# Spreading a chunk's decays once for full-width offset products, moving the clearing stores to another queue, and reordering a state-space scan, its output projection and the experts' ends

**Trace summary.** The page is one execution under the profiler, slowest core; times in us unless marked ns, Lnnn a source line. Parts: engine busy times, 40 slices in busy tenths (PEclk is TensorE's granted clock), DMA queues, the critical chain, the costliest instruction groups (busy, mean ns, idle before and its releaser), DMA issues.

```text
span 1621.2 us, 22157 instructions
## 1 busy us (share of the span) xinstructions
PE 1570.1 (97%) x8631; PEld 1331.7 (82%) x8631; DVE 1281.6 (79%) x1059; ACT 967.3 (60%) x821; POOL 54.8 (3%) x43
## 2 busy tenths in 40 slices
PE   9989999999989899999999999999999999999996
PEld 7888599998989777788888878888878888888885
DVE  6776545557667587988888888888888889888996
ACT  4414244443434552777777777777767777777773
POOL 3000000002000010100000000000000000000100
PEclk9999999999999999999999999999999999999998
DMA  9150365554543506899999999999999999999991
GB/s 322 61 197 1 128 191 185 194 184 139 173 145 142 196 27 236 308 394 394 395 390 388 381 370 367 384 377 394 376 377 367 386 374 386 387 382 378 393 397 68
DMA packets 221758, 459.39 MB, mean 283 GB/s; under 512 B 7684, under 2 KB 64736, under 8 KB 221664
## 3 DMA queue, kind: packets, MB, share of 16 engines
q1 hardware_dynamic: 208800, 434.95, 73.8%
q10 hardware_dynamic: 11152, 18.42, 3.1%
q0 software_dynamic: 1712, 4.68, 0.8%
HBM read 444.38 MB, written 13.63 MB: 283 GB/s over the span
## 4 chain that ended last, share of the span: by engine, by line
PE 87%; DVE 8%; ACT 2%; issue 1%; ACTq 1%; POOL 0%; DMA 0%; DVEq 0%; SPq 0%
PE ps L2318 19%; PE ps L2320 19%; PE ps L2319 19%; PE ps L1810 5%; PE ps L1811 5%; PE ps L1812 5%; PE ps L1803 2%; PE ps L2343 2%; DVE w_lo L1112 1%; PE ps L2089 1%; PE ps L2090 1%; PE ps L2091 1%; DVE arena L1141 1%; ACT w_hi L690 1%; PE ps L2009 1%
## 5 line engine op out<-in xcount | busy, mean ns | idle before, releaser
L1551 DVE TENSOR_TENSOR w_lo<-raw,w_hi 128x2048 fp32r<-128x2048 f32 x252 | 576.9, 2291 | 71.6 <-ACT w_hi L936 70.7
L936 ACT CAST w_hi<-raw 128x2048 fp32r<-128x2048 f32 x252 | 482.8, 1916 | 132.7 <-PE ps L2320 132.7
L2318 PE MATMUL ps<-w_hi,xg_hi 128*128 128x512 f32 x672 | 267.8, 399 | 6.6 <-DVE w_lo L1551 3.6
L2320 PE MATMUL ps<-w_hi,xg_lo 128*128 128x512 f32 x672 | 262.6, 391 | 0.0
L2319 PE MATMUL ps<-w_lo,xg_hi 128*128 128x512 f32 x672 | 261.8, 390 | 0.0
L1112 DVE TENSOR_TENSOR w_lo<-raw,w_hi 128x2048 fp32r<-128x2048 f32 (+1 forms) x72 | 170.1, 2367 | 112.3 <-ACT w_hi L690 112.3
L1810 PE MATMUL ps<-xT_hi,w_hi 128*128 128x256 f32 x768 | 219.9, 286 | 7.1 <-DVE arena L1433 6.8
L690 ACT CAST w_hi<-raw 128x2048 fp32r<-128x2048 f32 (+1 forms) x72 | 135.3, 1881 | 147.5 <-PE ps L1812 97.1
L1811 PE MATMUL ps<-xT_lo,w_hi 128*128 128x256 f32 x768 | 219.3, 286 | 0.0
L1812 PE MATMUL ps<-xT_hi,w_lo 128*128 128x256 f32 x768 | 219.1, 285 | 0.0
L1551 DVE TENSOR_TENSOR xT_lo<-raw,xT_hi 128x2048 fp32r<-128x2048 f32 x84 | 192.4, 2290 | 30.3 <-ACT xT_hi L936 30.3
(11 more groups left out here) (396 smaller groups left out, 2165.8 us busy)
## 6 DMA issues: line engine op xcount, KB each, us to landing
raw<-in_moe_w_gate SPq DMA_DIRECT2D x112, 1024.0 KB, 7.6
raw<-in_moe_w_up SPq DMA_DIRECT2D x112, 1024.0 KB, 8.3
raw<-in_moe_w_down SPq DMA_DIRECT2D x112, 1024.0 KB, 8.1
raw<-in_ssm_w_in SPq DMA_DIRECT2D x20, 1024.0 KB, 5.3
raw<-in_ffn_w_gate SPq DMA_DIRECT2D x11, 1024.0 KB, 5.4
raw<-in_ffn_w_up SPq DMA_DIRECT2D x11, 1024.0 KB, 5.4
raw<-in_ffn_w_down SPq DMA_DIRECT2D x11, 1024.0 KB, 4.9
raw<-in_even_w_in SPq DMA_DIRECT2D x10, 1024.0 KB, 13.2
```

What stands on the lines that cost most here:

```text
L936: act.copy(e_hi((n + 2 * odd) % CUT_E), raw[:, i, :]).then_inc(sem("hi_made"), 1)
L1551: TTO(e_lo(c), raw[:, n % RAW, :], e_hi(c).bitcast(F32), ALU.subtract).then_inc(lo_made, 1)
L2318: mm(out_ap, hi, whi, start=start, stop=False)
L2320: return mm(out_ap, lo, whi, start=False, stop=stop)
```

**Starting point.**

| what | value |
|---|---|
| time, median of 3 runs | 1630.93 us (1630.56 to 1632.22) |
| profiled execution, its own time / span | 1623.04 us / 1621.2 us |
| TensorE busy in matmul | 1570.1 us (97%) |
| VectorE busy | 1281.6 us (79%) |
| ScalarE busy | 967.3 us (60%) |
| granted TensorE clock, mean | 0.99 |
| chain that ended last | TensorE 87%, VectorE 8%, ScalarE 2%, ScalarE's queue 1% |

**Task.**

```python
def ssd_chunked(x, dt, a, bmat, cmat):      # chunks of 128 tokens, 32 heads of 64, 4 groups
    ...
    acs = jnp.cumsum(dA, axis=-1)
    seg = jnp.exp(jnp.where(causal, acs[..., :, None] - acs[..., None, :], -jnp.inf))
    cb = jnp.einsum("bclgn,bcsgn->bcgls", cc, bc)
    y_diag = jnp.einsum("bcgrls,bcsgrp->bclgrp", cb[:, :, :, None] * seg, xdt)
    ...
    y_off = jnp.einsum("bclgn,bcgrpn,bcgrl->bclgrp", cc, h_in, jnp.exp(acs))
    return (y_diag + y_off).reshape(Bsz, T, H, P)

def mamba2_mixer(...):
    z, xbc, dt = split_last(x @ w_in, ...)
    xbc = jax.nn.silu(causal_depthwise_conv(xbc, conv_w) + conv_b)
    y = ssd_chunked(...) + d_skip * xs
    y = y * jax.nn.silu(z)
    y = rms_norm(y by group, norm_w)
    return y @ w_out

def moe_swiglu(...):
    logits = xt @ w_router + b_router
    top_val, top_idx = lax.top_k(logits, 2)
    ...
    for e in range(N_EXPERTS):
        out = out + combine[:, e:e + 1] * swiglu(xt, w_gate[e], w_up[e], w_down[e])
```

**Change tried.**

- The cumulated decays of the second chunk are made from `dA_wide`, in which ScalarE has spread each head's `dA` over 64 columns once, in the input projection; each `offset_products` then makes one product of 128 columns for a pair of heads, where there were two of 64.
- The two stores that clear `x_slots` and `y_slots` go from ScalarE's queue, ahead of `segments(0)`, to the sync engine's, behind the sixth piece of the output projection.
- VectorE negates the cumulated decays in step 6 of the input projection, behind that step's low part; before, in step 8, ahead of it.
- In the scan the low part of the first output piece is made in two halves in rounds 5 and 6; before, whole in round 2. The next two pieces' high parts are made earlier, and the squares, group sums and `add_group` stand in another order. TensorE makes half of output piece 2 ahead of the sums of squares and waits for the mean only ahead of the bank that holds them.
- The slot numbers and the weights for bringing rows back are computed among the first expert's pieces; before, ahead of them.
- In the last expert the last transposition of `eh` stands in the middle of the previous `down`.

```diff
+DT_AT, SP_AT, DA_AT, COLS_AT, ACS_AT = 3, 5, 6, 6, 8
+        dA_wide = raw[:, RAW - 1, :]
 # sync engine
                 piece(n, n % RAW_D, rows(w_out1, 2 * i, 2))
+                if i == RAW_D - 1:
+                    sp.wait_ge(sem("pool_set"), 2)
+                    sp.dma_start(x_slots[0:E * P, :]..., zerob...).then_inc(sem("slots_cleared"), 16)
+                    sp.dma_start(y_slots[(E - 1) * P:, :]..., zerob...).then_inc(sem("slots_cleared"), 16)
 # ScalarE, input projection and scan
+                if m == ACS_AT + 1:
+                    act.wait_ge(sem("dA_made"), 1)
+                    act.copy(dA_wide.rearrange("p (h d) -> p h d", d=SD), bc(dA[:, 1, :], SD)).then_inc(sem("dA_spread"), 1)
...
-            act.wait_ge(sem("pool_set"), 2)
-            act.dma_start(x_slots[0:E * P, :]..., zerob...).then_inc(sem("slots_cleared"), 16)
-            act.dma_start(y_slots[(E - 1) * P:, :]..., zerob...).then_inc(sem("slots_cleared"), 16)
             segments(0)
...
+            act.wait_ge(sem("y_made"), SG)
+            act.wait_ge(sem("xdec_made"), 1)
+            out_high(N2 + 1)
             offset_decay(0)
             offset_decay(1)
             y_high(0)
-            y_square(0)
             offset_decay(2)
             y_high(1)
-            out_high(N2 + 1)
             offset_decay(3)
+            act.wait_ge(sem("y_made"), TT * SG)
+            out_high(N2 + 2)
+            y_square(0)
             y_square(1)
             y_high(2)
+            y_square(2)
             y_high(3)
-            y_square(2)
             y_square(3)
-            out_high(N2 + 2)
 # VectorE, input projection and scan
-                if m == ACS_AT:
+                n = N1 + m + CUT
+                if n < N2:
+                    dense_low(n, n % RAW_D, n % CUT)
+                if m == COLS_AT:
                     dve.wait_ge(sem("acs_made"), 1)
                     link(TS(nacs[:, :, :], ps[:, 7, 64:64 + TT * SH]..., -1.0, None, ALU.mult))
                     TTO(sdd[:, :], ps[:, 7, 128:160], nacs[:, 0, :], ALU.add).then_inc(sem("ssm_cols"), 1)
-                n = N1 + m + CUT
-                if n < N2:
-                    dense_low(n, n % RAW_D, n % CUT)
...
+            def first_out_low(cs):
+                i, c = N2 % RAW_D, out_c(N2)
+                return TTO(w_lo[:, c, cs], raw[:, i, cs], w_hi[:, c, cs].bitcast(F32), ALU.subtract)
             for i in range(TT * SG):
-                if i == 2:
+                if i == SG + 1:
                     dve.wait_ge(sem("state_made"), SG)
-                    dense_low(N2, N2 % RAW_D, out_c(N2))
+                    dve.wait_ge(sem("dense_hi_made"), N2 + 1)
+                    first_out_low(slice(0, PIECE // 2))
+                if i == SG + 2:
+                    first_out_low(slice(PIECE // 2, PIECE)).then_inc(d_lo_made, 1)
...
             offset_add(2)
+            dve.wait_ge(sem("yoff_made"), SG)
+            out_low(N2 + 1)
             offset_add(3)
             y_low(1)
-            out_low(N2 + 1)
-            over_chunks(0)
-            over_chunks(1)
+            out_low(N2 + 2)
+            for g in range(SG):
+                over_chunks(g)
+            dve.wait_ge(sem("y_ss"), 1)
+            TS(ymean[:, :], ps[:, 3, 0:TT * SG], 1.0 / (SI // SG), RMS_EPS, ALU.mult, ALU.add).then_inc(sem("y_mean"), 1)
+            out_low(N2 + 3)
             y_low(2)
-            over_chunks(2)
-            over_chunks(3)
+            out_low(N2 + 4)
             y_low(3)
-            out_low(N2 + 2)
-            dve.wait_ge(sem("y_ss"), 1)
-            TS(ymean...)
-            for n in range(N2 + CUT, NPRE):
-                out_low(n)
-                ... group_add(g, t) behind out_low(N2 + 4) and out_low(N2 + 6)
+            def add_group(g):
+                dve.wait_ge(d_piece_used, CUT + N2 + 2 * g + 2)
+                for t in range(TT):
+                    last = group_add(g, t)
+                last.then_inc(sem("y_summed"), 1)
+            dve.wait_ge(sem("y_rn"), 1)
+            add_group(0)
+            out_low(N2 + 5)
+            out_low(N2 + 6)
+            dve.wait_ge(sem("y_summed"), 1)
+            add_group(1)
+            out_low(N2 + 7)
 # VectorE, first expert: slot_rows, slot_numbers, slot_weights hold the instructions that stood ahead of yacc
-            def expert_head(it, odd, previous, previous_e, back=False):
+            def expert_head(it, odd, previous, previous_e, back=False, first=False):
                 for n in range(START, HEAD_END):
+                    if first and n == START + 8:
+                        slot_rows()
+                    if first and n == START + 11:
+                        slot_numbers()
+                    if first and n == START + 14:
+                        slot_weights()
 # TensorE
             def offset_products(q):
                 b = 2 * (q % 2)
+                if q == 0:
+                    pe.wait_ge(sem("dA_spread"), 1)
...
-                    for r in range(2):
-                        last = mm(ps[64 * r:64 * r + 64, b + 1, c * P:(c + 1) * P], dA[:, 1, 2 * j + r:2 * j + r + 1].to_broadcast([P, SD]),
-                                  tri, start=True, stop=True)
+                    last = mm(ps[:, b + 1, c * P:(c + 1) * P], dA_wide[:, j * P:(j + 1) * P], tri, start=True, stop=True)
...
                 if g == 1:
                     pe.wait_ge(sem("yoff_added"), 4)
+                    y_out(2, 0)
                     pe.wait_ge(sem("ysq_summed"), SG)
                     ... sums of squares, into bank 3 (before: bank 0)
-                    pe.wait_ge(sem("y_mean"), 1)
+                    y_out(2, 1, True).then_inc(d_piece_used, 1)
+                    y_out(3, 0)
+                    y_out(3, 1).then_inc(d_piece_used, 1)
...
-            def down(it, odd, j, n, by_half=False, main=None):
+            def down(it, odd, j, n, by_half=False, main=None, turn_next=False):
                 for half in range(PPU):
+                    if half and turn_next:
+                        turn_h(it, j + 1)
...
                 else:
-                    turn_h(it, ESTEPS - 1)
                     down(it, odd, ESTEPS - 1, place(ESTEPS - 1, 2, False), by_half)
```

More of the change, by code:

```diff
@@ L109 @@
 NPRE = N2 + N_OUT
-DT_AT, SP_AT, DA_AT, ACS_AT = 3, 5, 6, 8
+DT_AT, SP_AT, DA_AT, COLS_AT, ACS_AT = 3, 5, 6, 6, 8
 def dn_bank(q):
@@ L534, in _ @@
                 piece(n, n % RAW_D, rows(w_out1, 2 * i, 2))
+                if i == RAW_D - 1:
+                    sp.wait_ge(sem("pool_set"), 2)
+                    sp.dma_start(x_slots[0:E * P, :].rearrange("(p r) (s c) -> p (r s) c", p=P, c=256),
+                                 zerob[:, :].bitcast(F32).unsqueeze(1).to_broadcast([P, 4 * E, 256])).then_inc(sem("slots_cleared"), 16)
+                    sp.dma_start(y_slots[(E - 1) * P:, :].rearrange("(p r) (s c) -> p (r s) c", p=P, c=256),
+                                 zerob[:, :].bitcast(F32).unsqueeze(1).to_broadcast([P, 4 * (1 + 2 * TT), 256])).then_inc(sem("slots_cleared"), 16)
             if limit < 5:
@@ L868, in _ @@
             act.wait_ge(sem("B_turned"), 1)
-            act.copy(Btok[:, :], ps[:, 0, :]).then_inc(sem("B_copied"), 1)
+            act.copy(Btok[:, :], ps[:, 0, :]).then_inc(sem("bc_copied"), 1)
             for t in range(TT):
                 act.wait_ge(sem("cb_made"), t + 1)
-                act.copy(cb[:, 4 * t:4 * t + 4, :], ps[:, 2 + t, :].rearrange("p (g c) -> p g c", g=SG)).then_inc(sem("cb_copied"), 1)
+                act.copy(cb[:, 4 * t:4 * t + 4, :], ps[:, 2 + t, :].rearrange("p (g c) -> p g c", g=SG)).then_inc(sem("bc_copied"), 1)
             def segments(i):
@@ L1467, in gated @@
                 link(TTO(yg, yg, zT[:, 4 * g:4 * g + 4, t * P:(t + 1) * P], ALU.mult))
+            def first_out_low(cs):
+                i, c = N2 % RAW_D, out_c(N2)
+                return TTO(w_lo[:, c, cs], raw[:, i, cs], w_hi[:, c, cs].bitcast(F32), ALU.subtract)
             for i in range(TT * SG):
-                if i == 2:
+                if i == SG + 1:
                     dve.wait_ge(sem("state_made"), SG)
-                    dense_low(N2, N2 % RAW_D, out_c(N2))
+                    dve.wait_ge(sem("dense_hi_made"), N2 + 1)
+                    first_out_low(slice(0, PIECE // 2))
+                if i == SG + 2:
+                    first_out_low(slice(PIECE // 2, PIECE)).then_inc(d_lo_made, 1)
                 dve.wait_ge(sem("seg_made"), 8 * (i + 1))
-                dve.wait_ge(sem("cb_copied"), TT)
+                dve.wait_ge(sem("bc_copied"), 1 + TT)
                 if i >= 2:
@@ L1504, in group_add, with over_chunks @@
                 return STT(xt, ps[:, b:b + 2, :], yrn[:, SG * t + g:SG * t + g + 1], xt, ALU.mult, ALU.add)
+            def over_chunks(g):
+                dve.wait_ge(sem("ysq_made"), g + 1)
+                link(TTO(ysq[g][:, 0:512], ysq[g][:, 0:512], ysq[g][:, 512:1024], ALU.add))
```

(61 more changed lines are left out.)

**Outcome.** New time over old: 0.9858, so faster.

The changed kernel takes 1606.57 us (median of 4 runs, 1603.93 to 1607.88) against 1630.74 us (4 runs, 1624.07 to 1632.22): 24.2 us less. The ratio is 0.9858, with a 95% interval of 0.9827 to 0.9888, which is 18 to 28 us.

A forecast was written before the change was run, and what follows sets the result against it. TensorE was taken as the limit in the experts, with gains where it waits elsewhere and at the first expert's start and last's end. 7 + 2 + 2.8 + 1.4 = 13.2 us less gave 1617.5 us, range 1611.5 to 1623.

The forecast's parts named there:

- The store's issue, 7 us: Scan: with the store off ScalarE, round 2 starts at 540.0 instead of 547.09; 7 us, part of it TensorE's clock.
- The input projection, "should be covered", nothing counted: Input projection: VectorE's earlier wait should be covered by the pieces ready ahead; no gain or loss counted.
- The offset products, nothing counted: Scan: the narrower offset work is hidden behind a high part now taken first on ScalarE; nothing counted.
- The output projection, 2 us: Output projection: the 1.80 us wait for the second piece and the idle around the sums of squares go; 2 us counted.
- The wait that the forecast feared: Output projection: TensorE may wait for its banks, as the mean precedes three low parts and the first group's addition comes late.
- The first expert, 2.8 us: First expert's start: the 3.6 us wait for a low part, after VectorE's 3.1 us on slot numbers, shrinks; 2.8 us.
- The last expert, 1.4 us: Last expert's end: TensorE's 1.4 us wait for the transposed product goes; 1.4 us.
- The way in which it would have ended slower: Weight loads: two stores' issue, twice 8.1 us, delays the last output pieces, against 13 won; about 1634 us, slower 0.03.

**Why the direction was right and the size was wrong.**

The main cause: TensorE, the limit of this kernel, stopped waiting in layer 1 for work that stood in the wrong place in other engines' lists. Three such waits carry most of the 24.2 us: a store's issue on ScalarE's queue (7.4 us when the two stores were put back into the changed kernel), VectorE's late negated decays in the input projection (6.1 us when they alone were moved) and the slot numbers ahead of the first expert (4.2 us when they alone were moved). These were measured in different kernels, so their sum of 17.7 us is only a guide. The output projection (1.6 us between the two profiles) and the last expert's wait of 1.4 us were not tried alone; with them it would be 20.7 us, and 3.5 us are not assigned, within an interval of 18 to 28 us. The wide offset products, for which the change is named, bring nothing in sum: without them and without their copy the changed kernel took 1607.26 us instead of 1606.57.

A part of what was won is TensorE's clock, not waiting. Between the cumulated decays and the last expert's scatter the old kernel's profile has the granted clock at 0.50, which is 1.2 GHz instead of 2.4, in three stretches: 454.4 to 461.2, 539.7 to 546.6 and 587.5 to 590.9 us. TensorE was busy in 13.6 us of them. The changed kernel's profile has one, of 3.4 us, all of it busy. By an estimate, half of the busy time as loss, that is 6.8 and 1.7 us.

The forecast was 13.2 us less, as 7 + 2 + 2.8 + 1.4.

- **The store's issue, 7 us: right.** The store of 2.5 MB took 8.10 us to issue on ScalarE's queue, and the first exponentials stood behind it. The way from the projection's end to them fell from 14.8 to 8.2 us, and with the stores put back the changed kernel took 1613.94 us, 7.4 more. The forecast put a part of it on TensorE's clock, and that is there: from 535 to 550 us the granted clock was 0.77 with the stores put back and 1.00 without. Moved alone in the old kernel they brought 4 us (interval 1 to 5): the way to the first exponentials fell by the same 6.6 us, but the output projection then took 50.8 us instead of 49.2, with a wait of 1.9 us instead of 0.6 for VectorE's mean of the squares. That is one profile of each.
- **The input projection, "should be covered", nothing counted: the step that failed.** VectorE's two instructions that negate the cumulated decays moved from step 8 of the projection to step 6. The forecast saw that VectorE would then wait earlier, took that to be covered by the pieces ready ahead, and put the change here at nothing. It didn't ask who waits for the two instructions. The page had the answer in one group: TensorE sat idle 7.1 us ahead of its projection products, 6.8 of it until the second of the two. Moved alone, they made the kernel 6.1 us faster (1623.36 against 1629.5), and the projection 6.3 us shorter (72.3 against 78.6). That is not the wait alone: 2.3 us of waits for low parts remained, and some 2 us fit the clock, which in the old kernel was 0.50 for 4.7 us after TensorE had resumed and with the decays moved 1.00 throughout.
- **The offset products, nothing counted: right in sum, for another reason.** The forecast had them hidden behind a high part. They are on the path: between the first exponential and the first output product the time fell by 2.9 us, from 0.34 us less for each of 16 pairs of heads; that would be 5.4 us, and what became of the rest was not followed. But ScalarE's copy that spreads the decays (1.90 us) delays the next high part: TensorE's waits in the projection are 3.9 us where they are 2.3 without the copy, the clock falls to 0.50 for 3.4 us behind the longest of them, and the projection takes 75.6 us instead of 72.4. In the old kernel the wide products alone changed nothing either (1629.42 against 1629.5): TensorE came to the output projection 3.0 us sooner and waited 3.72 us instead of 1.80 for the second low part. So the 3.0 us that the projection won in the two profiles are 6.2 less 3.2.
- **The output projection, 2 us: about right, from one profile of each.** It took 47.6 us after 49.2, and the wait of 1.80 us for the second piece is gone. The wait that the forecast feared is there: TensorE idles 1.86 us for the late addition of the first group. This is the row of the changed kernel's timeline:

```profile
594.52 0.50 PE L2283 MATMUL ps<-w_hi,y_hi 128*128 128x512 f32 x1 [1.86 <-DVE x_tok L1520]
```

- **The first expert, 2.8 us: too small, since the gap was priced at its length.** From its first product to its first down product it took 26.2 us before and 23.1 after, 3.1 less; with the slot numbers moved alone the kernel took 4.2 us less (interval 2.4 to 6.7). But the profiled execution of the old kernel is one whose gap cost only itself. Three other kernels with the same code there were profiled at a granted clock of 0.66 to 0.69 in the 10 us around the gap, and took 28.7 to 29.0 us, 5.6 to 5.9 more than without the gap. The Trainium skill, on its page "TensorE: Matmul & The Clock Gate", section "What's actually happening", says that the chip sets the clock by recent activity and that its watch runs freely and doesn't start with the kernel; the traces agree, with one gap of 3.5 to 3.6 us that lowered the clock in the profiles of three of four kernels and not in the fourth.
- **The last expert, 1.4 us: right, as far as the profiles show.** The wait of 1.4 us is 0.0 after. The stretch that holds it, from the first down product to the first scatter, took 930.3 to 933.0 us in the five profiles without this part of the change and 928.5 to 929.8 in the three with it.
- **The way in which it would have ended slower**, the two stores holding up the loads on the sync engine's queue, did not happen: the issue there took 11.02 us, ended at 524.00, and the next load was not due until 555.11.

So of the 11 us that were missing, 5.9 are the projection and the offset products together (3.0 + 2.9 between the two profiles; 6.2 are the decays' alone), and some 2.6 to 2.8 are the clock at the first expert. What is left, about 2 us, isn't settled, for each kernel has one profile. Two things bear on it. What lies ahead of the change, the same in all eight profiles, took between 443.4 us, in the old kernel's profile, and 447.9. And that profile had a mean granted clock of 0.990, where 25 other runs of the old kernel had 0.985 to 0.989 and took 1624.78 to 1634.54 us; the changed kernel's four had 0.992 to 0.993. So the old kernel mostly loses more to the clock than its profile shows. That this profile had the first expert at the full clock was the luck of one execution, and the forecast was worked out from it.

**What to carry to other kernels.**

When an instruction is moved within an engine's list, look up who waits for it, not only whether its own engine has room: one group of the page, with its releaser, pointed at 6 us here. A gap of the engine that sets the time can cost its length and a stretch at the lower clock behind it, in some executions and not in others, so its length in one profile can be too low a price. It can also be too high, where another wait takes its place. A faster step pays only if nothing was put into another engine's list to feed it, and if what comes next is ready sooner too.

**What was not expected of the hardware.**

A store's issue can hold the engine that issues it, here for longer than most of its computing instructions. The rows of the DMA views of the kernel before and after, with the time from issue to landing:

```profile
y_slots<-zerob ACTq DMA_DIRECT2D x1, 2560.0 KB, 20.8
```

```profile
y_slots<-zerob SPq DMA_DIRECT2D x1, 2560.0 KB, 23.4
```

The issue itself took 8.10 us on ScalarE's queue and 11.02 us on the sync engine's, behind a store of 4 MB whose issue took 0.65 and 0.66 us. The Trainium skill, on its page "DMA: Bandwidth & Descriptors", section "Issuing engines are not separate DMA queues", says that the sequencer's time to start a DMA is usually small beside the DMA itself. Here it is 8.10 of 20.8 us, so the measurement differs; why the second store takes it and the first does not was not tried.
